# Modulation products cut into 16 units and spread over four stages

## The diff under test

One unit is now one vector: 8 tiles of 128 x 1024, each multiplied by four 32-column products of 256 columns, a copy of 256 columns, two turning products, and one addition. The 16 units go to four stages: 3 to the gate preparation, 6 to pairs 0 to 5 of the recurrence, 4 to even attention, 3 to causal attention. The tiles are reordered in memory to match. The condition rows are put through Silu at the program's start. In even attention the linear part's output reuses the score halves of banks 5 and 6, its state update is written in quarters to bank 5, and bank 7 is freed for the units.

```diff
-DENSE = [("mod1", 16), ("gdn_in", 32), ("mod2", 128), ("gdn_out", 8), ("ffn_in", 44), ("ffn_out", 22),
-         ("even_in", 18), ("even_out", 8), ("odd_in", 24), ("odd_out", 8)]
+DENSE = [("mod1", 16), ("gdn_in", 32), ("mod_prep", 24), ("mod_core", 48), ("gdn_out", 8), ("ffn_in", 44), ("ffn_out", 22),
+         ("even_in", 18), ("mod_even", 32), ("even_out", 8), ("odd_in", 24), ("mod_odd", 24), ("odd_out", 8)]
+UNITS = {"mod_prep": 3, "mod_core": 6, "mod_even": 4, "mod_odd": 3}
+MOD_UNIT = {"mod_prep": 0, "mod_core": 3, "mod_even": 9, "mod_odd": 13}
...
+    def mod_tile(self, eng, part, unit, k, bank):
+
+        n = TILE0[part] + KD * unit + k
+        v = self.c1[:, 2 * k:2 * k + 1] if 8 * (MOD_UNIT[part] + unit) < 32 else self.c2[:, k:k + 1]
+        eng.wait_ge(self.w_loaded[n % RING], 16 * (n // RING + 1))
+        w = self.ring[:, n % RING, :].rearrange("p (q m) -> p q m", q=4)
+        for q in range(4):
+            mm = eng.matmul(bank[32 * q:32 * q + 32, 0:256], v.to_broadcast([P, 32]), w[:, q, :], start=(k == 0), stop=(k == KD - 1))
+        mm.then_inc(self.w_done, 1)
+
+    def mod_turn(self, eng, rows, bank):
+
+        for n in range(2):
+            mm = eng.matmul(bank[:, 256 + 4 * n:260 + 4 * n], rows[:, n * P:(n + 1) * P], self.C("pick4"), start=True, stop=True)
+        return mm
+
+    def mod_keep(self, eng, part, unit, bank):
+
+        at = 16 + 8 * (MOD_UNIT[part] + unit)
+        return eng.tensor_tensor(self.mod_all[:, at:at + 8].rearrange("p (q n) -> p q n", q=4),
+                                 bank[:, 256:264].rearrange("p (n q) -> p q n", q=4),
+                                 self.S("mod_b", at, at + 8).rearrange("p (q n) -> p q n", q=4), ALU.add)
...
     def gdn_prepare(self):
...
             def _(sp):
+                self.load_until(sp, w0 + KD * UNITS["mod_prep"], ahead=0)
                 sp.wait_ge(rows_kept, 2)
...
+                self.load_until(sp, w0 + KD * UNITS["mod_prep"])
                 sp.wait_ge(rows_out, 64)
...
                     last = squares(n)
+                    if n in (14, 20):
+                        mod_copy([14, 20].index(n))
...
                 for n in range(24):
                     turn(n)
+                    if n >= 2:
+                        mod_step(n - 2)
+                    if n in (15, 21):
+                        mod_end([15, 21].index(n))
...
+                for t in range(22, KD * UNITS["mod_prep"]):
+                    mod_step(t)
                 pe.wait_ge(joined, 1)
...
     def gdn_core(self):
...
-        w0 = TILE0["mod2"]
+        w0 = TILE0["mod_core"]
         steps = [0, 0, 2, 1, 1, 2, 2]
-        groups = 8
+        groups = UNITS["mod_core"]
...
-            act.activation(rows, self.bank[7][:, :], ACT.Copy).then_inc(s["modk"], 1)
+            act.activation(rows, self.bank[7][:, 0:256], ACT.Copy).then_inc(s["modk"], 1)
...
     def even_attention(self, qa, ka, va, band, vb, rb, o, free):
...
-        lob = [self.bank[5 + half][:, 256:512].rearrange("p (a b) -> p a b", a=2) for half in range(2)]
-        ub = self.bank[7][:, :]
-        kb = self.bank[7][:, 0:256].rearrange("p (a b) -> p a b", a=2)
+        lob = ab
+        ub = self.bank[5][:, 256:512]
+        kb = self.bank[6][:, 256:512].rearrange("p (a b) -> p a b", a=2)
...
                     for c in range(2):
-                        mm = pe.matmul(ub[:, c * 256:c * 256 + 256], kdn[b % 2][part, c, :],
-                                       vb[part, b, c * 256:c * 256 + 256], start=True, stop=True)
+                        for half in range(2):
+                            hh = 2 * c + half
+                            mm = pe.matmul(ub[rows[half], c * P:(c + 1) * P], kdn[b % 2][part, c, 64 * half:64 * half + 64],
+                                           vb[part, b, hh * P:(hh + 1) * P], start=True, stop=True)
...
                 for n in range(4):
                     if n + 1 < 4:
                         scores(n + 1, 0)
+                    mod_steps(n, range(0, 4))
                     turn(n, 0)
                     turn(n, 1)
                     linear_scores(n)
+                    mod_steps(n, range(4, 6))
                     if n + 1 < 4:
                         scores(n + 1, 1)
                     linear_chunk(n, 0)
+                    mod_steps(n, range(6, 8))
                     turn(n, 2)
                     turn(n, 3)
                     value(n, 0)
                     linear_chunk(n, 1)
+                    pe.wait_ge(m["kept"], n + 1)
+                    self.mod_turn(pe, mod_rows, self.bank[7]).then_inc(m["turned"], 1)
                     value(n, 1)
...
                 def linear_out(b):
                     act.wait_ge(g["o"], 2 * b + 2)
+                    act.wait_ge(g["st"], 2 * b + 2)
...
     def causal(self, q, k, v, band, o, free):
...
+        SPAN = 10
...
+                    unit, step = divmod(j, SPAN)
+                    if unit < UNITS["mod_odd"] and step < KD:
+                        if unit >= 1 and step == 0:
+                            pe.wait_ge(mod_added, unit)
+                        self.mod_tile(pe, part, unit, step, self.bank[7])
+                    if unit < UNITS["mod_odd"] and step == KD + 1:
+                        pe.wait_ge(mod_kept, unit + 1)
+                        self.mod_turn(pe, mod_rows, self.bank[7]).then_inc(mod_out, 1)
```

More of the change, by code:

```diff
@@ L178, in __init__ @@
         self.mod = {n: self.cols(m0 + 48 * i, 48) for i, n in enumerate(
-            ["lat", "even", "odd", "ctx", "g1", "g1c", "tmp", "tmp2"])}
+            ["lat", "even", "odd", "ctx", "g1", "g1c", "tmp", "cond"])}
+        self.c1, self.c2 = self.mod["cond"][:, 0:16], self.mod["cond"][:, 16:24]
         self.x = self.view(x0, KD, L)
@@ L273, in begin @@
         f = self.free0 + KD * (L + LC)
-        cs, cond = self.view(f, KD, 2), self.view(f + 16, KD, 32)
+        cs, cond = self.c1.rearrange("p (k s) -> p k s", k=KD), self.view(f + 16, KD, 32)
         rows = [self.cols(f + 512 + 512 * i, 512) for i in range(4)]
@@ L298, in _ @@
                 act.activation(cs, c1, ACT.Silu).then_inc(s["silu"], 1)
+                act.activation(self.c2, self.S("c2"), ACT.Silu)
                 act.preload_act_table_set(LN_EXP)
@@ L746, in gdn_prepare @@
         rows_out = self.sem("rows_stored")
+        made, out, added = (self.sem("prep_mod_" + n) for n in ["kept", "turned", "added"])
+        part, w0 = "mod_prep", TILE0["mod_prep"]
+        mod_rows = [self.cols(f + 3968 + 256 * i, 256) for i in range(2)]
+        mod_bank = [self.bank[7], self.bank[4]]
         turns = [(self.vT, self.vnat, c, g) for c in range(6) for g in range(2)] + \
@@ L777, in squares, with mod_copy @@
                     return last
+                def mod_copy(i):
+                    act.wait_ge(self.w_done, w0 + KD * i + KD)
+                    if i >= 2:
+                        act.wait_ge(out, i - 1)
+                    act.activation(mod_rows[i % 2], mod_bank[i % 2][:, 0:256], ACT.Copy).then_inc(made, 1)
                 act.wait_ge(g1, 1)
@@ L797, in _ @@
                 act.activation(k_r, k_sums, ACT.Exp, scale=-0.5).then_inc(kr, 1)
+                mod_copy(2)
             @block.tensor
@@ L815, in turn, with mod_step, mod_end @@
                     mm.then_inc(turned, 1)
+                def mod_step(t):
+                    unit, k = divmod(t, KD)
+                    if k == 0 and unit >= 2:
+                        pe.wait_ge(added, unit - 1)
+                    self.mod_tile(pe, part, unit, k, mod_bank[unit % 2])
+                def mod_end(i):
+                    pe.wait_ge(made, i + 1)
+                    self.mod_turn(pe, mod_rows[i % 2], mod_bank[i % 2]).then_inc(out, 1)
                 for n in range(24):
                     turn(n)
+                    if n >= 2:
+                        mod_step(n - 2)
+                    if n in (15, 21):
+                        mod_end([15, 21].index(n))
                     if n == 11:
@@ L824, in _ @@
                                           self.g[:, c, 8 * d:8 * d + 8], start=True, stop=True)
-                        pe.matmul(self.bank[7][:, 0:96], self.C("ones"), self.g.rearrange("p a b -> p (a b)"),
+                        pe.matmul(self.bank[6][:, 128:224], self.C("ones"), self.g.rearrange("p a b -> p (a b)"),
                                   start=True, stop=True).then_inc(g4, 1)
+                for t in range(22, KD * UNITS["mod_prep"]):
+                    mod_step(t)
                 pe.wait_ge(joined, 1)
                 for c in range(6):
-                    at = self.bank[4 + c // 4][0:32, P * (c % 4):P * (c % 4) + P]
+                    at = self.bank[5 + c // 4][0:32, P * (c % 4):P * (c % 4) + P]
                     mm = pe.transpose(at, both[:, c, :], self.C("ident"))
                 mm.then_inc(rows_turned, 1)
+                mod_end(2)
             @block.vector
@@ L858, in _, with mod_add @@
```

(106 more changed lines are left out.)

## The program it belongs to

```python
s_lat = jax.nn.silu(c)[:, None, :]
mod_l = jnp.split(s_lat @ w_mod[i] + b_mod[i], 6, axis=-1)     # first block
x_lat = x_lat + mod_l[2] * y_lat
...
cond = jax.nn.silu(c)                                          # second block
for layer in range(DEPTH_2):
    mod = (cond @ ada_w[layer] + ada_b[layer])[:, None, :]
    shift1, scale1, gate1, shift2, scale2, gate2 = jnp.split(mod, 6, axis=-1)
    h = _rms(x, norm1_w[layer]) * (1 + scale1) + shift1
```

## Where the time went without the edit

| what | before |
|---|---|
| median of 3 runs | 2988.86 us (2982.18 to 2996.46) |
| profiled execution, its own time | 2997.55 us |
| its span | 2995.8 us |
| TensorE busy | 2758.4 us (92%) |
| VectorE busy | 1477.0 us (49%) |
| ScalarE busy | 633.4 us (21%) |
| mean granted TensorE clock | 0.958 |
| DMA | 614.90 MB, mean 205 GB/s |

### One profiled run, no edit

One profiled execution on the slowest core, in us unless ns is written; L12 is line 12 of the kernel. 1 busy time (PEld: TensorE's weight loads), 2 busy tenths in 40 slices (PEclk: granted clock), 3 DMA queues, 4 the chain that ended last, 5 costly groups with the idle time before them and its releaser, 6 DMA issues. The chain is left out here.

```text
span 2995.8 us, 36467 instructions
## 1 busy us (share of the span) xinstructions
PE 2758.4 (92%) x13936; PEld 1773.3 (59%) x13936; DVE 1477.0 (49%) x2933; ACT 633.4 (21%) x1410; POOL 158.1 (5%) x169
## 2 busy tenths in 40 slices
PE   6998789999999999989888989999799899899998
PEld 4877667788947888867664433333378545333332
DVE  4767465657626677456443233334554724233334
ACT  3211444445521111011232100000202521000000
POOL 0000021222100000000010000000000000000000
PEclk8999899999999999999889999999999999999999
DMA  6111266663032222312104899999622036999998
GB/s 257 57 43 56 75 214 246 239 229 130 12 105 77 85 85 85 92 51 99 43 7 179 327 420 417 420 420 421 268 99 70 15 158 253 418 420 421 421 420 355
DMA packets 112919, 614.90 MB, mean 205 GB/s; under 512 B 12944, under 2 KB 13408, under 8 KB 62944
## 3 DMA queue, kind: packets, MB, share of 16 engines
q1 hardware_dynamic: 102464, 576.76, 49.4%
q0 software_dynamic: 9120, 31.49, 3.0%
q10 hardware_dynamic: 1152, 4.19, 0.3%
HBM read 603.87 MB, written 8.51 MB: 204 GB/s over the span
## 5 line engine op out<-in xcount | busy, mean ns | idle before, releaser
L2990 PE MATMUL bank<-arena 128*32 128x512 f32 (+2 forms) x2048 | 435.8, 610 | 15.6 <-DMA arena<-in_w 14.8
L442 PE MATMUL bank<-arena 128*128 128x256 f32 x1776 | 409.7, 385 | 26.8 <-ACT arena L410 9.7
L442 PEld LDWEIGHTS bank<-arena 128*128 128x128 f32 x1776 | 338.7, 192 | 95.6 <-issue 29.0
L2990 PEld LDWEIGHTS bank<-arena 128*32 128x32 f32 (+2 forms) x2048 | 149.4, 135 | 274.7 <-issue 273.7
L3014 PE MATMUL bank<-arena 128*32 128x512 f32 (+2 forms) x1024 | 224.7, 634 | 24.0 <-DMA arena<-in_w 22.3
L3028 PE MATMUL bank<-arena 128*128 128x512 f32 x480 | 235.2, 613 | 5.6 <-DVE arena L3144 1.8
L255 PE MATMUL bank<-arena 128*128 128x512 f32 (+1 forms) x608 | 217.0, 515 | 14.8 <-DVE arena L695 13.9
L3158 DVE SCALAR_TENSOR_TENSOR arena<-bank,arena 128x512 f32<-128x512 f32 x240 | 180.2, 751 | 77.0 <-PE bank L3028 64.1
L255 PEld LDWEIGHTS bank<-arena 128*128 128x128 f32 x608 | 119.0, 197 | 110.2 <-issue 101.6
L3014 PEld LDWEIGHTS bank<-arena 128*32 128x32 f32 (+2 forms) x1024 | 76.6, 139 | 168.7 <-issue 166.1
L3028 PEld LDWEIGHTS bank<-arena 128*128 128x128 f32 x480 | 76.6, 188 | 161.5 <-DVE arena L3158 96.5
(11 more groups left out here) (472 smaller groups left out, 4047.2 us busy)
## 6 DMA issues: line engine op xcount, KB each, us to landing
arena<-in_w SPq DMA_DIRECT2D x384, 1024.0 KB, 18.9
arena<-in_dense SPq DMA_DIRECT2D x308, 512.0 KB, 4.5
arena<-core_rows POOLq DMA_DIRECT2D x48, 256.0 KB, 6.5
arena<-in_xT SPq DMA_DIRECT2D x2, 2048.0 KB, 12.6
token_rows<-arena ACTq DMA_DIRECT2D x8, 512.0 KB, 4.8
gdn_gate<-arena POOLq DMA_DIRECT2D x8, 256.0 KB, 2.8
arena<-gdn_gate SPq DMA_DIRECT2D x1, 2048.0 KB, 7.8
arena<-band_bias POOLq DMA_DIRECT2D x2, 1024.0 KB, 6.1
```

The costliest lines, as they stand in the source:

```text
L442: mm = pe.matmul(out, w[:, k, :], x[:, k, :], start=(k == 0), stop=(k == K1 - 1))
L2990: mm = pe.matmul(self.bank[2 + t][part, :], xT[i % 2][:, 2 * q + k, part], w[j][:, k, t, :], start=(q == 0 and k == 0), stop=(q == 3 and k ...
```

## A guess before measuring

TensorE was taken to bound the recurrence, while the preparation, even attention and causal attention left it unfilled. 42 us off the recurrence less 18 us added (4, 8 and 6) gave 24 us, so 2965 us, range 2945 to 2984.

## On the chip

The edit saved 1.1% of the run time.

| what | after |
|---|---|
| median of 5 runs | 2960.91 us (2955.57 to 2964.93) |
| the kernel before beside them, 5 runs | 2988.86 us (2982.18 to 2997.52) |
| ratio to the kernel before | 0.9887, 95% interval 0.9871 to 0.9903 |
| profiled execution, its own time | 2961.15 us, span 2959.4 us |
| mean granted TensorE clock | 0.967 (0.958 before) |

The kernel became faster by 1.1%, 28 us.

What follows compares the result with a forecast made beforehand.

Steps and rivals of the forecast that it cites:

- The recurrence is bound by TensorE, and little of the modulation work hides there: Recurrence: TensorE is the limit, busy 267.2 of 274 us over seven pairs; little of the tiles' 9.9 us a pair hides.
- 42 us come off the recurrence: Recurrence: pairs 6 and 7 lose all modulation work, about 16 us; pairs 0 to 5 keep 8 of 16 tiles, 26 us.
- The price of a unit: Recurrence: 16 weight tiles cost about 8 us a pair, 39.1 against 31.25; going from 16 to 8 put at 4.3 us.
- The preparation costs +4 us, with the tiles' arrival as its limit: Gate preparation: 24 tiles added, 15 us of TensorE; their arrival at 1.25 us a tile is the tighter limit; +4 us.
- The row that the forecast read: Gate preparation: TensorE busy 7.1 of 20 us, read as the stage not filling TensorE.
- Even attention costs +8 us: Even attention: 32 tiles, 20 us of TensorE, half before a transpose waiting 11.0 us for GpSimd; clock may rise; +8 us.
- Causal attention costs +6 us, since VectorE and ScalarE pace it: Causal attention: 24 tiles, 15 us of TensorE, in a stage paced by VectorE and ScalarE; +6 us.
- the forecast's own row: Causal attention: TensorE busy 58.0 of 66 us, read as the stage not filling TensorE.
- The forecast's other side: Both attentions pay their 35 us in full, TensorE running in order; transfers hold preparation 10 us; kernel about 2992 us.

## Looking back

### Why the prediction was right in its sum and wrong in its terms

The forecast was 2965 us, 24 us less than before; the kernel took 2960.9, 28 us less. The main cause of the gain is that four of the ten units that left the recurrence went to even attention, where they cost nothing: with these four put back into the recurrence the kernel took 2980.4 us, a ratio to the kernel before of 0.9954 (0.9938 to 0.9970) against 0.9887 for the change. The new layout of even attention (6.5 us) and the recurrence's waits for tiles, now gone (7.6 us), add to it. The other six units cost as much in their new places as in the old: with these six put back into the recurrence the kernel took 2960.4 us, a ratio of 0.9899 (0.9878 to 0.9920).

- **The recurrence is bound by TensorE, and little of the modulation work hides there: right.** With a quarter of the bytes loaded, the seven pairs 1 to 7 still took 266 of 273 us.
- **42 us come off the recurrence: too little; 51.6 did.** The price of a unit came out right (4.2 us forecast; 4.3 to 4.5 each when three, four and six were put back), but by luck. It was the difference between seven pairs with modulation work and four without, said to be alike otherwise. Three of the seven have no query part, and with one unit each such a pair took 32.2 us where one with a query part took 35.4, so the price came out too low. The wait for tiles was counted into it, so it came out too high. What was missing is that wait as a term of its own, since the units that stay lose it too: at 16 tiles a pair TensorE and its weight loads waited 7.9 us for transfers, and a quarter of the bytes alone saved 7.6. Ten units at 4.4 us and this 7.6 are 51.6.
- **The preparation costs +4 us, with the tiles' arrival as its limit: the wrong limit and the wrong size; with the handover it was 14.6.** The waits view shows no wait of TensorE for a tile. TensorE did four transpose records (0.66 us) and one tile (0.64) in turn, VectorE's wait for the transposes rose from 5.7 to 19.3 us, and the stage became 8.5 us longer. The row that the forecast read, TensorE busy 7.1 of 20 us, lies for the most part behind the transposes; the units stand among them, where TensorE was busy in 10 of 10 us (345 to 355 us). Even so, of the 16.6 us by which TensorE's busy time grew (19.4 to 36.0), about half hid. What that saved was lost behind the stage, in the handover, where six prefetched tiles, 3 MB, ran beside the small stores and loads that carry the gate rows into the recurrence: 6.1 us. The first load back came 1.5 us later, it was used 7.5 us after its issue in place of 3.9, and the last 1.0 us came after that. With the preparation's units put into the recurrence both went, to 31.0 and 13.5 us. That the loads made the handover longer is read from these times: with the six loads alone issued later it was still 17.5 us, since they then ran beside the loads of the gate rows, and no run left them out alone.
- **Even attention costs +8 us: wrong in sign; it became 11.9 us shorter.** The forecast named both reasons (units ahead of a transpose that waits for GpSimd, and a clock that may rise) and gave them too little. With the new layout but no units the stage took 83.5 us at a granted clock of 0.75; with the units 78.1 us at 0.96 (79.6 to 81.3 at 0.94 to 0.96 in three other kernels with them). So 6.5 us came from the layout, which the forecast left out (state products on 64 x 64 weights, 10.5 to 6.5 us), and 5.4, or as little as 2, from the units: they added 20.4 us of TensorE time, but its other work there, added up by line, fell by 15.0 us and its wait for GpSimd by 8.3.
- **Causal attention costs +6 us, since VectorE and ScalarE pace it: wrong; it was 13.8.** Three units are 192 records at 0.077 us, 14.8 us, and nearly all of it showed. TensorE was the busiest engine there, 57.5 of the 64.3 us, so 8 us could not have hidden wherever the units stood, and the forecast's own row (58.0 of 66) left room for no less than 7. The rest showed because the work stands in TensorE's queue between the scores that VectorE is waiting for: VectorE's wait for them rose from 6.2 us (3.4 and 2.8) to 18.3 (9.3 and 9.0). With the units taken out the stage was back at 64.1 us.

The waits of VectorE in causal attention, in the trace before and in the trace after (us in total, times, longest):

```profile
DVE arena L2526 <- PE bank L2497: 3.4, 7, 0.6
DVE arena L2527 <- PE bank L2497: 2.8, 6, 1.1
```

```profile
DVE arena L2606 <- PE bank L2568: 9.3, 12, 2.3
DVE arena L2605 <- PE bank L2568: 9.0, 13, 1.6
```

That the sum came out close is luck, since the errors largely cancelled: forecast -42 + 4 + 8 + 6 = -24, in the two traces -51.6 + 14.6 - 11.9 + 13.8 = -35.1. The forecast's other side, in which both attentions pay in full, the preparation loses 10 us and nothing is gained, came true in causal attention and the preparation; even attention, and the 9.6 us more from the recurrence, refuted it. Counted by units, four units out of the recurrence are worth 17.6 us, even attention 11.9, the wait for tiles 7.6, and the six others lose 2.0 (28.4 paid, 26.4 saved): 35.1.

The clock in even attention bears out what the Trainium skill says under "TensorE: Matmul & The Clock Gate", section "What's actually happening": "the default state is throttled, and activity releases the throttle". Here 0.73 and 0.75 are means over stretches at the two levels, 1.2 and 2.4 GHz: before, TensorE ran at 0.50 in 10 us in which it was busy 5.45 us, and after at 1.00 in 10 us in which it was busy 7.87. A full stretch is not at once a fast one: just behind that slow stretch before, TensorE was busy in 10 of 10 us (1480 to 1490) at a mean of 0.59. The windows view of these three, two before and one after:

```profile
1470.00:1480.00 10.00, 5.45 (x26) 3.15 (x24) 3.36 (x11) 3.67 (x18) 2.05 (x2) 0.50 0.00 0
1480.00:1490.00 10.00, 10.00 (x51) 8.49 (x50) 5.74 (x11) 0.98 (x2) 0.00 (x0) 0.59 0.00 0
```

```profile
1450.00:1460.00 10.00, 7.87 (x94) 5.17 (x82) 5.43 (x13) 1.85 (x6) 3.75 (x2) 1.00 0.87 315
```

That the clock alone made TensorE's other work shorter, and not also the order of its waits, was not tried apart; the record lengths (transposes 365 to 281 ns, in the same layout) point to the clock.

### What to carry to other kernels

Idle time of TensorE in a stage's average is no room for more work by itself. First compare it with what is added: causal attention had 6.8 us of it for 14.8 us of products. Then look at who waits for TensorE's next result: every product put ahead of that result can lengthen the stage, so look for the wait that TensorE itself has, and put the work just ahead of it. Of the stages tried here, the one that ran at a low granted clock between TensorE's waits was the best place for independent products: it took 20 us of them at no cost. Where bulk prefetches ran beside a small store and load on the critical path, that path was 6.1 us longer here: issue them where no such path runs.

When a price is read as the difference between two groups of rows, check that the groups differ in nothing else: here three of seven pairs lacked a part that the others had.

### What the runs showed that was not expected

- Twenty us of added products did not lengthen even attention: it took 83.5 us at a clock of 0.75 without them, and with them 78.1 us at 0.96 (79.6 and 79.7 at 0.96, and 81.3 at 0.94, in three other kernels with the same units).
- Six loads of 512 KB raised the time from the load of a gate row to its use from 3.9 to 7.5 us.
- Four state products of 64 x 64 weights in place of two of 64 x 128 took 6.5 us in place of 10.5 over the stage, at a clock of 0.75 and 0.73.
